# Leaving out the products of ones with ones in a decoder step on eight cores

### Which function is being tuned?

```python
proj = rms_norm(y, g_mix_pre) @ w_in               # q, k, v, u
y = y + rms_norm(concat(attention(q, k, v), s5(u)) @ w_out, g_mix_post)
q = rms_norm(y, g_mem_pre) @ w_mq                  # memory attention
p = softmax(q @ mk.T * MEM_HEAD_DIM ** -0.5)
y = y + rms_norm((p @ mv) @ w_mo, g_mem_post)
h = rms_norm(y, g_ffn_pre)
y = y + rms_norm((silu(h @ w_gate) * (h @ w_up)) @ w_down, g_ffn_post)
```

### Which lines change?

The function `keep_busy` and its four calls go, and with them the parameter `fill`. All other instructions and waits stay in their order.

```diff
-        def keep_busy(b, n):
-
-            for _ in range(n):
-                mm(bank(b)[:, 0:P], ones[:], ones[:], start=True, stop=True)
-
         e.wait_ge(S("par_in"), 16)
-        keep_busy(7, 10)
-
         first_features()
...
-        def turn_tokens(src, full, ready, done=0, fill=0):
+        def turn_tokens(src, full, ready, done=0):
...
                 ins.then_inc(S(full), 1)
-                keep_busy(7, fill)
...
         ins.then_inc(S("ms_full"), 1)
-        keep_busy(7, 10)
         for i in range(3):
             e.wait_ge(S("dm"), i + 1)
...
         dense("mo", 0, om_hi, om_lo)
-        keep_busy(7, 11)
-        turn_tokens(y_tok, "x2_full", "y_new", 2, 4)
+        turn_tokens(y_tok, "x2_full", "y_new", 2)
```

### Where does the old version spend its time?

How to read it: one execution, slowest core, us unless ns; L and a number is a source line. 1 busy time by engine, 2 the same in 40 slices (tenths; PEclk the granted TensorE clock), 3 DMA queues, 4 the chain that set the end, 5 groups by cost and what they waited for, 6 DMA issues and landing times.

```text
span 372.0 us, 7404 instructions; the slowest of 8 cores (361.9 to 372.0 us)
## 1 busy us (share of the span) xinstructions
PE 333.9 (90%) x3165; PEld 306.0 (82%) x3165; DVE 263.3 (71%) x449; ACT 207.8 (56%) x287; POOL 9.4 (3%) x11
## 2 busy tenths in 40 slices
PE   3999999889999999897987898789878999999991
PEld 3999999789998899686986887689767888888870
DVE  0869999867986799624468492815779888888833
ACT  2796524394636653564438415725685777676641
POOL 3000000500000000000000000000000000000000
PEclk9999999999999999999899899999999999999997
DMA  6997332640307500699763089439999999999600
GB/s 189 314 262 282 114 115 84 217 154 4 110 4 168 202 2 0 194 293 330 185 223 135 0 249 327 148 128 299 337 339 346 325 340 338 336 351 347 246 2 30
DMA packets 14153, 75.06 MB, mean 202 GB/s; under 512 B 3500, under 2 KB 3884, under 8 KB 5928
## 3 DMA queue, kind: packets, MB, share of 16 engines
q1 hardware_dynamic: 11232, 71.38, 58.5%
q10 hardware_dynamic: 2568, 2.16, 2.2%
q0 software_dynamic: 320, 1.05, 0.9%
HBM read 73.73 MB, written 0.85 MB: 200 GB/s over the span
## 4 chain that ended last, share of the span: by engine, by line
PE 71%; DVE 11%; DMA 6%; ACT 5%; issue 4%; another core or an unknown queue 1%; SPq 0%; DVEq 0%; ACTq 0%
PE pall L1291 14%; PE pall L1293 13%; PE pall L1292 13%; PE pall L1306 12%; DVE ring_lo L323 4%; DMA ring<-in_w_units 4%; PE pall L1321 3%; ACT w_hi L423 2%; PE pall L1360 1%; DMA first<-in_first 1%; PE pall L1566 1%; PE pall L1338 1%; PE pall L1531 1%; PE pall L1651 1%
## 5 line engine op out<-in xcount | busy, mean ns | idle before, releaser
L323 DVE TENSOR_TENSOR ring_lo<-ring,w_hi 128x2048 fp32r<-128x2048 f32 x59 | 133.8, 2286 | 36.9 <-ACT w_hi L423 36.6
L423 ACT ACTIVATE w_hi<-ring 128x2048 fp32r<-128x2048 f32 x59 | 111.2, 1909 | 16.2 <-DMA ring<-in_w_units 10.2
L1291 PE MATMUL pall<-w_hi,x_hi 128*68 128x256 f32 (+2 forms) x304 | 85.9, 283 | 3.5 <-DVE ring_lo L323 3.4
L1293 PE MATMUL pall<-w_hi,x_lo 128*68 128x256 f32 (+2 forms) x304 | 85.4, 281 | 0.0
L1292 PE MATMUL pall<-ring_lo,x_hi 128*68 128x256 f32 (+2 forms) x304 | 85.1, 280 | 0.1
L1291 PEld LDWEIGHTS pall<-w_hi,x_hi 128*68 128x68 f32 (+2 forms) x304 | 44.5, 146 | 6.3 <-DVE ring_lo L323 4.0
L1292 PEld LDWEIGHTS pall<-ring_lo,x_hi 128*68 128x68 f32 (+2 forms) x304 | 44.3, 146 | 1.5 <-issue 0.2
L1293 PEld LDWEIGHTS pall<-w_hi,x_lo 128*68 128x68 f32 (+2 forms) x304 | 44.3, 146 | 0.8 <-issue 0.2
L1291 PE MATMUL pall<-w_hi,mn_hi 128*128 128x256 f32 x64 | 19.2, 300 | 3.8 <-DVE ring_lo L323 3.8
L1291 PE MATMUL pall<-w_hi,hT_hi 128*68 128x512 f32 x44 | 17.4, 395 | 2.5 <-DVE hT_lo L795 2.5
L1306 PE MATMUL pall<-x_hi,w_hi 128*128 128x256 f32 x96 | 19.4, 284 | 0.0
(11 more groups left out here) (321 smaller groups left out, 654.3 us busy)
## 6 DMA issues: line engine op xcount, KB each, us to landing
ring<-in_w_units SPq DMA_DIRECT2D x61, 1024.0 KB, 10.1
xn<-in_x_win ACTq DMA_DIRECT2D x2, 516.0 KB, 8.8
xn<-in_x_win SPq DMA_DIRECT2D x2, 516.0 KB, 11.8
m_raw<-in_mem_win SPq DMA_DIRECT2D x1, 1024.0 KB, 25.2
mkT_s<-in_mem_k_cache SPq DMA_DIRECT2D x1, 1024.0 KB, 6.7
mv_s<-in_mem_v_cache SPq DMA_DIRECT2D x1, 1024.0 KB, 10.8
consts<-in_consts SPq DMA_DIRECT2D x1, 640.0 KB, 16.0
ring<-in_w_first SPq DMA_DIRECT2D x2, 256.0 KB, 9.6
```

The costliest lines, as they stand in the source:

```text
L323: e.tensor_tensor(ring_lo[r][:], ring[r][:], high(n)[:].bitcast(F32), ALU.subtract).then_inc(S("w_lo"), 1)
L423: e.activation(high(u)[:], ring[place[u]][:], ACT.Copy).then_inc(S("w_hi_ready"), 1)
L1291: mm(out, x_h, wh[:, cols], start=first, stop=False)
L1293: return mm(out, x_l, wh[:, cols], start=False, stop=last)
```

### How fast was the old version?

| what | value |
|---|---|
| median of 3 runs | 376.45 us (376.44 to 378.31) |
| the profiled execution's own time, and its span | 373.84 us, 372.0 us on core 2 |
| TensorE products, busy | 333.9 us (90%) |
| VectorE, busy | 263.3 us (71%) |
| ScalarE, busy | 207.8 us (56%) |
| products of ones (L1360) | 78, 12.0 us busy, 317 ns mean |
| granted TensorE clock, mean of core 2 | 0.984 |
| chain that ended last | TensorE 71%, VectorE 11%, DMA 6%, ScalarE 5% |

### Faster or slower?

Change in run time: +0.64%.

The kernel takes 379.59 us (median of 9 runs, 378.17 to 409.05) against 376.89 us (median of 9, 374.81 to 386.32). The ratio is 1.0064, with a 95% interval of 1.0033 to 1.0094: slower, by 1.2 to 3.5 us, 2.4 us in the middle.

A forecast was written before the change was run, and what follows sets the result against it. The prediction took TensorE to bound the kernel in two of the three places changed. Its losses of 2.0 + 1.7 + 0.3 = 4.0 us, less 0.5 for later waits, gave 380.0 us, range 377.0 to 383.0.

The forecast's parts named there:

- Leaving the products out gives nothing back at the start: Before the first real product: removing ten source products (20 executed) saves nothing, as x's low half is ready only at about 10.67 us.
- The start costs 2.0 us: First real products: without products of ones ahead they meet the lower clock where TensorE is the limit, losing about 2.0 us.
- The middle costs 1.7 us: Pause behind the memory attention's scores: it grows from 1.57 to 4.1 us, and the lowered clock then loses 1.7 us.
- The third place costs 0.3 us net: Behind the mo product and between transposes: a 1.7 us clock drop against 1.0 us saved, counted as only 0.3 us net.
- Later waits absorb 0.5 us: After the places of loss: 0.5 us is taken off the summed loss for what later waits absorb.

### Why was the prediction right, and in which terms it was off?

The main cause: without its idle work, TensorE does real work at 1.2 GHz in two stretches that it limits itself, the first projection and the products behind the softmax of the memory attention. Averaged over the eight cores, the first takes 22.30 us instead of 20.33, the second 12.66 instead of 11.35. With the work put back in both places, and only there, the kernel took 375.81 us, 1.0019 of the kernel before (0.9984 to 1.0054); with the start alone put back it stayed at 1.0057 (1.0008 to 1.0105), with the middle alone at 1.0107 (1.0070 to 1.0145). The whole change measures 1.0064 (1.0033 to 1.0094); that the kernel with the middle put back lies above it is not explained, but the intervals overlap. By the mean span of the eight cores the start is worth about 1.5 us (370.6 with the middle alone put back against 369.1 with both) and the middle about 0.8 (369.9 with the start alone), which together is close to the 2.4 us of the whole.

- *Leaving the products out gives nothing back at the start, since x_lo releases the first real product.* Right: it starts at 10.43 us after and 10.27 before, as the mean of the cores.
- *The start costs 2.0 us, computed from 231 ns a product against 125.* Right: 1.97 us. The real products run 0.43 us a pair instead of 0.24 for about as long as the products of ones had run slowly. The reading behind the term was off in one point: the products of ones hardly speed up while they run. On seven of the eight cores before, they start 0.21 us apart to the last. The pace rises behind them, 0.2 to 1.5 us into the real products; after the change it rises 3.3 to 6.1 us into them.
- *The middle costs 1.7 us.* The mechanism was right, the term too large: 1.31 us. The granted clock of the stretch was taken as lost time, but part of the low clock falls on waits, for dm and for the probabilities, in which TensorE has nothing to do. The kernel before shows the price on one core: core 4 had 3.4 us of low clock there by itself, as much as the prediction reckoned with, and needed 12.16 us for the step, the other seven 11.24 or 11.25, so it lost 0.9 us and not 1.7. After the change three cores have these 3.4 us and need the same 12.2; four have over 5 us of low clock and need 13.0 to 13.2.
- *The third place costs 0.3 us net.* Wrong in sign: the step from the transposes to the first down product became 0.36 us shorter. The transposes are no longer held up by a set of 8 products, which had 0.94 us of the chain of waits before, and the low clock behind them is hidden. That it is hidden could be read in the kernel before: cores 1 and 2 took 18.31 and 18.32 us for the step, and core 1 had 3.4 us of low clock in it while core 2 had none. VectorE and ScalarE set the pace there; both are busy for all of 275 to 280 us. The set of 8 in the chain before:

```profile
262.15 0.47 PE pall L1600 x4
262.62 0.94 PE pall L1360 x8
263.56 0.26 PE pall L1600 x4
```

- *Later waits absorb 0.5 us.* In the traces the cores are 3.08 us later at L1354 and 2.78 us at the products with dm, so 0.3 us went on the way.
- *Not foreseen:* the stretch behind the squares of x, 0.95 us longer. Seven of eight cores have a low clock there after, two before. Whether the change brings it is not shown. The kernel with both places put back has the same instructions for TensorE as the one before up to that point and past it; seven of its eight cores have the low clock there as well, and its time is 1.0019 of before. With the start alone put back four of eight have it, and in the five profiles without products of 128 columns at the start six to eight of eight.

The predicted 380.0 us, 3.55 us more than the 376.45 then known, is near the measured median of 379.59; the measured ratio is worth 2.4 us. The forecast was on the right side with the right cause, and about a microsecond too large: the middle by 0.4 us and the third place by 0.7. With the measured terms its sum is 1.97 + 1.31 - 0.36 - 0.3 = 2.6 us. That 380.0 lies only 0.4 us from the measured median is in part luck, since the median of before rose by 0.44 us, to 376.89, with more runs.

The Trainium skill, page "TensorE: Matmul & The Clock Gate", Part 1: The HAM clock gate, puts it that the default state is throttled, and activity releases the throttle. The traces agree: the first products of a run go at about half the pace, those of ones at 231 ns each against 125 in the middle, real ones at 0.43 us a pair against 0.24, and 3.97 us of idle time before the products with dm comes with a granted clock of 0.58 from 238 to 243 us. In one run products ahead did not help: behind 20 products of 2 columns, 4.43 us busy, the real ones went at 0.43 us a pair from 9.62 to about 15.4 us.

### What carries over to other kernels?

Work whose result nobody reads can pay if it fills time in which TensorE would wait anyway and real products that TensorE limits follow at once; here the kernel without any such products measures 1.0064, and 1.0019 with the 20 source products of two such places put back. The same filling in front of a stretch that VectorE and ScalarE limit shortened nothing that the step shows, and a set of 8 between two transposes took 0.94 us of the chain, of which 0.36 came back. Price a low clock by the products that run in it, not by its length, and judge it core by core: the trace of the kernel before already had cores with and without it.

### What did the runs show that was not expected?

- The granted clock reads 1.00 from the first microsecond of the trace, while the pace of the first products is that of 1.2 GHz; only the durations show the slow start.
- Twenty products of 128 x 128 ones with 2 columns take 4.43 us, those with 128 columns 4.64 us: the loads of the stationary operand are busy for 4.34 us of either, so at the low clock they set the time. Behind the narrow ones the real products kept the low pace for 3.2 to 5.8 us on all eight cores; behind the wide ones, with both places put back, for 0.2 us on seven cores and 3.4 us on the eighth. Why that one differs was not tried.
- Twenty-four such 2-column products, the squares of x, are often followed by a low clock in an otherwise full stretch; on core 6 after the change the pairs go from 0.24 to 0.43 us apart at 37.45 us and back at 40.88, with no pause before:

```profile
33.97 2.35 PE L1346 MATMUL pall<-first,xn 128*128 128x2 f32 x24
36.18 0.48 PE L1306 MATMUL pall<-x_hi,w_hi 128*128 128x256 f32 x2
...
37.87 0.64 PE L1306 MATMUL pall<-x_hi,w_hi 128*128 128x256 f32 x2
38.30 0.63 PE L1306 MATMUL pall<-x_lo,w_hi 128*128 128x256 f32 x2
...
40.88 0.40 PE L1306 MATMUL pall<-x_lo,w_hi 128*128 128x256 f32 x2
```

  A core that has it needs about 1.5 us more to the next small products (L1354) (before: 9.54 us on core 4, 8.02 on core 2). Which cores have it changes from run to run: two, four and seven of eight in the three profiles with wide products of ones at the start. Why one core has it and the next does not was not tried.
